# Expert gate/up with token columns as weights and the expert matrix streamed in three rounded terms

### Which function is being tuned?

```python
def moe(h, w_router, b_router, w_gu, b_gu, w_down, b_down):
    logits = (hf @ w_router + b_router).astype(jnp.float32)
    top_logit, top_idx = lax.top_k(logits, TOP_K)
    top_w = jax.nn.softmax(top_logit, axis=-1)
    ...
        gu = xe @ w_gu[e] + b_gu[e]
        gate, up = gu[:, :D_FF], gu[:, D_FF:]
        gate = jnp.minimum(gate, SWIGLU_LIMIT)
        up = jnp.clip(up, -SWIGLU_LIMIT, SWIGLU_LIMIT)
        act = (up + 1.0) * gate * jax.nn.sigmoid(SWIGLU_ALPHA * gate)
        return act @ w_down[e] + b_down[e]
    ...
    y = jax.ops.segment_sum(yb * buf_w[:, None].astype(yb.dtype), buf_tok, num_segments=t)
```

### What does the change do?

Gate/up is done the other way round: the turned tokens (128x96) are the weights and the expert matrix is streamed 512 columns wide into four banks, in three rounded terms. For this ScalarE casts all twelve slots of an expert into four rounded buffers that gate/up and down share (`hi`), and VectorE writes each difference over its slot (`lo`). x is split in the same way. The bias, split into hi and lo rows, is added by a product with a selecting matrix (`sel`) that GpSimd writes for each expert. The norm's gain is now applied ahead of the gather (`xn2`). The output has tokens on the partitions, so the activation runs on 96x1024 tiles, the sigmoid is written to banks 0 and 1, and the result is turned before it is split. On TensorE the order is gate/up of expert n, turn of the next x, down of expert n-1, turn of the activations of n. The loads follow in that order.

```diff
-        xn2 = at("xn2", M + 32, [P, TT, D])
+        xn2 = at("xn2", M + 145, [P, TT, D])
+        gf_row = at("gf_row", M + 4, [P, D])
...
+        lo = [at(f"lo{s}", M + kb, [P, 2 * D], F32R) for s, kb in
+              enumerate([48, 56, 64, 72, 80, 88, 97, 105, 145, 153, 165, 173])]
+        hi = [at(f"hi{i}", M + kb, [P, 2 * D], F32R) for i, kb in enumerate([32, 40, 0, 8])]
...
+        xT_hi = at("xT_hi", M + 117, [P, CT, CAP], F32R)
+        xT_lo = at("xT_lo", M + 120, [P, CT, CAP], F32R)
+        actT_hi = at("actT_hi", M + 123, [P, CT, CAP], F32R)
+        actT_lo = at("actT_lo", M + 126, [P, CT, CAP], F32R)
+        zg = at("zg", M + 129, [P, FF])
+        zu = at("zu", M + 133, [P, FF])
+        yr = at("yr", M + 133, [P, D])
+        b_raw = at("b_raw", M + 137, [2 * NE, 2 * FF])
+        b_gu = at("b_gu", M + 137, [P, 2 * FF], F32R)
+        b_hi = at("b_hi", M + 173, [2 * NE, 2 * FF], F32R)
...
-            def load_expert(n, e):
-                for s in range(SLOTS):
-                    if s == 7:
-                        sp.wait_ge(gu_done, 4 * n)
-                    elif s == 11:
-                        sp.wait_ge(y_done, 2 * n)
-                    else:
-                        sp.wait_ge(slot_used, 10 * (n - 1) + (s + 1 if s < 7 else s))
+            def load_gate_up(n, e):
+                for s in range(GU_SLOTS):
+                    sp.wait_ge(gu_used, GU_SLOTS * (n - 1) + s + 1)
                     load_slot(e, s)
+            def load_down(n, e):
+                for r in range(4):
+                    sp.wait_ge(dn_used, 4 * (n - 1) + r + 1)
+                    load_slot(e, GU_SLOTS + r)
...
+            with sp.Fori(1, NE - 1) as e:
+                load_gate_up(e + 1, e + 1)
+                load_down(e, e)
+            load_down(NE - 1, NE - 1)
...
+            def turn_act(n, c):
+                pe.wait_ge(act_ready, n + 1)
+                pe.wait_ge(xT_lo_ready, c + 2)
+                for kt in range(CT):
+                    tr = nc.tensor.transpose(bank[6 + kt // 4][:, (kt % 4) * CAP:(kt % 4 + 1) * CAP],
+                                             zg[0:CAP, kt * P:(kt + 1) * P], ident[0:CAP, 0:CAP])
+                tr.then_inc(at_done, 1)
+            def gate_up(n, c):
+                pe.wait_ge(sel_ready, n + 1)
+                pe.wait_ge(xT_lo_ready, c + 1)
                 for b in range(4):
-                    mm = gate_up(GU_SLOTS - 2, b)
-                    if b == 3:
-                        mm.then_inc(slot_used, 1)
-                    gate_up(GU_SLOTS - 1, b).then_inc(gu_done, 1)
-                turn_x(c + 1)
-                pe.wait_ge(yr_ready, 2 * n + 2)
+                    nc.tensor.matmul(bank[b][0:CAP, :], sel[:], b_gu[:, b * NCOL:(b + 1) * NCOL],
+                                     start=True, stop=False)
+                for s in range(GU_SLOTS):
+                    pe.wait_ge(gu_lo, GU_SLOTS * n + s + 1)
+                    terms = ((xT_hi, hi[s % 4]), (xT_hi, lo[s]), (xT_lo, hi[s % 4]))
+                    if s < GU_SLOTS - 1:
+                        for a, w in terms:
+                            for b in range(4):
+                                mm = nc.tensor.matmul(bank[b][0:CAP, :], a[:, s, :], w[:, b * NCOL:(b + 1) * NCOL],
+                                                      start=False, stop=False)
+                    else:
+                        for b in range(4):
+                            for i, (a, w) in enumerate(terms):
+                                mm = nc.tensor.matmul(bank[b][0:CAP, :], a[:, s, :], w[:, b * NCOL:(b + 1) * NCOL],
+                                                      start=False, stop=(i == 2))
+                            if b == 1:
+                                mm.then_inc(gate_done, 1)
+                    mm.then_inc(gu_used, 1)
+            def down(n):
+                pe.wait_ge(yr_ready, n + 1)
                 for r in range(4):
-                    pe.wait_ge(dn_lo_ready, 4 * n + r + 1)
-                    pe.wait_ge(act_lo_ready, 4 * n + r + 1)
+                    pe.wait_ge(dn_lo, 4 * n + r + 1)
                     for kk in range(2):
                         kt = 2 * r + kk
-                        for i, (a, w) in enumerate(((act_hi, dn_hi[r]), (act_hi, dn_lo[r]), (act_lo, dn_hi[r]))):
+                        for i, (a, w) in enumerate(((actT_hi, hi[r]), (actT_hi, lo[GU_SLOTS + r]), (actT_lo, hi[r]))):
                             for n2 in range(2):
                                 mm = nc.tensor.matmul(bank[4 + n2][0:CAP, :], a[:, kt, :],
                                                       w[:, kk * D + n2 * NCOL:kk * D + (n2 + 1) * NCOL],
                                                       start=(kt == 0 and i == 0), stop=(kt == CT - 1 and i == 2))
-                                if kt == CT - 1 and i == 2:
-                                    mm.then_inc(y_done, 1)
-                    if r < 3:
-                        mm.then_inc(slot_used, 1)
+                    mm.then_inc(dn_used, 1)
+            def one_pass(n0, c0):
+                gate_up(n0, c0)
+                turn_x(c0 + 1, None)
+                turn_act(n0, c0)
+                with pe.Fori(1, NE) as e:
+                    gate_up(n0 + e, c0 + e)
+                    turn_x(c0 + e + 1, n0 + e)
+                    pe.wait_ge(actT_lo_ready, n0 + e)
+                    down(n0 + e - 1)
+                    turn_act(n0 + e, c0 + e)
+                pe.wait_ge(actT_lo_ready, n0 + NE)
+                down(n0 + NE - 1)
...
+            act.wait_ge(braw_in, 32)
+            nc.scalar.copy(b_gu[0:NE, :], b_raw[0:NE, :])
+            nc.scalar.copy(b_hi[NE:2 * NE, :], b_raw[NE:2 * NE, :]).then_inc(bhi_ready, 1)
...
+            def gate_up_hi(n, slots, first=False, second=False):
+                for s in slots:
+                    act.wait_ge(w_in_s[s], 16 * (n + 1))
+                    if s >= 4:
+                        act.wait_ge(gu_used, GU_SLOTS * n + s - 3)
+                    elif second:
+                        act.wait_ge(gu_used, GU_SLOTS * n + s - 3)
+                    elif not first:
+                        act.wait_ge(dn_used, 4 * (n - 2) + s + 1)
+                    nc.scalar.copy(hi[s % 4][:], wslot[s][:]).then_inc(gu_hi, 1)
+            def down_hi(n, r, last=False):
+                act.wait_ge(w_in_s[GU_SLOTS + r], 16 * (n + 1))
+                if last:
+                    act.wait_ge(dn_used, 4 * (n - 1) + r + 1)
+                else:
+                    act.wait_ge(gu_used, GU_SLOTS * (n + 1) + r + 5)
+                nc.scalar.copy(hi[r][:], wslot[GU_SLOTS + r][:]).then_inc(dn_hi, 1)
+            def sigmoid(n):
+                act.wait_ge(z_ready, n + 1)
+                nc.scalar.activation(banks[0:CAP, 0:2, :].rearrange("p b n -> p (b n)"), zg[0:CAP, :], ACT.Sigmoid,
+                                     scale=ALPHA).then_inc(sg_ready, 1)
+            def x_T_hi(c):
+                act.wait_ge(xt_done, c + 1)
+                nc.scalar.copy(xT_hi[:].rearrange("p (j k) c -> p j (k c)", j=2),
+                               banks[:, 6:8, 0:4 * CAP]).then_inc(xT_hi_ready, 1)
+            def act_T_hi(n):
+                act.wait_ge(at_done, n + 1)
+                nc.scalar.copy(actT_hi[:].rearrange("p (j k) c -> p j (k c)", j=2),
+                               banks[:, 6:8, 0:4 * CAP]).then_inc(actT_hi_ready, 1)
+            def take_y(n, last=False):
+                act.wait_ge(dn_used, 4 * n + 4)
+                act.wait_ge(rows_left, n + 1)
+                act.wait_ge(act_ready, n + (1 if last else 2))
+                nc.scalar.copy(yr[0:CAP, :], banks[0:CAP, 4:6, :].rearrange("p b n -> p (b n)")).then_inc(yr_ready, 1)
+            def one_pass(n0, c0, first):
+                if first:
+                    gate_up_hi(n0, range(2), first=True)
+                x_T_hi(c0)
+                if first:
+                    gate_up_hi(n0, range(2, 4), first=True)
+                else:
+                    for s in range(4):
+                        act.wait_ge(w_in_s[s], 16 * (n0 + 1))
+                        act.wait_ge(dn_used, 4 * (n0 - 1) + s + 1)
+                        nc.scalar.copy(hi[s][:], wslot[s][:]).then_inc(gu_hi, 1)
+                gate_up_hi(n0, range(4, GU_SLOTS))
+                sigmoid(n0)
+                x_T_hi(c0 + 1)
+                gate_up_hi(n0 + 1, range(4), second=True)
+                with act.Fori(1, NE - 1) as e:
+                    act_T_hi(n0 + e - 1)
+                    gate_up_hi(n0 + e, range(4, GU_SLOTS))
+                    for r in range(4):
+                        down_hi(n0 + e - 1, r)
+                    sigmoid(n0 + e)
+                    x_T_hi(c0 + e + 1)
+                    gate_up_hi(n0 + e + 1, range(4))
+                    take_y(n0 + e - 1)
+                act_T_hi(n0 + NE - 2)
+                gate_up_hi(n0 + NE - 1, range(4, GU_SLOTS))
                 for r in range(4):
```

(204 more changed lines are left out.)

107 lines of the change are left out of this document (16 added, 91 removed).

### What does the profiler show before the change?

The page is one execution under the profiler, slowest core; times in us unless marked ns, Lnnn a source line. Parts: engine busy times, 40 slices in busy tenths (PEclk is TensorE's granted clock), DMA queues, the critical chain, the costliest instruction groups (busy, mean ns, idle before and its releaser), DMA issues.

```text
span 1991.3 us, 32606 instructions
## 1 busy us (share of the span) xinstructions
PE 1888.6 (95%) x12553; PEld 1655.0 (83%) x12553; DVE 1091.2 (55%) x1669; ACT 692.0 (35%) x856; POOL 320.8 (16%) x244
## 2 busy tenths in 40 slices
PE   6996867998999999999999999999999999999987
PEld 5884656886868899989998999989998999899956
DVE  3799998467534444444445353545354444444475
ACT  4242432144233342334323332334233432343235
POOL 1067560032000011001211110011110111101000
PEclk9998988999999999999999999999999999999979
DMA  5321222222365989898888989888889888899561
GB/s 176 116 73 53 69 68 74 64 74 74 115 254 193 332 335 330 307 330 344 319 325 315 334 332 320 317 335 333 313 309 344 324 329 306 330 333 323 199 273 42
DMA packets 106177, 484.78 MB, mean 243 GB/s; under 512 B 11208, under 2 KB 12192, under 8 KB 72832
## 3 DMA queue, kind: packets, MB, share of 16 engines
q1 hardware_dynamic: 97712, 463.84, 63.9%
q0 software_dynamic: 8368, 20.50, 3.1%
q10 hardware_dynamic: 64, 0.02, 0.0%
HBM read 476.31 MB, written 16.78 MB: 248 GB/s over the span
## 4 chain that ended last, share of the span: by engine, by line
PE 85%; DVE 12%; ACT 1%; issue 1%; DMA 1%; SPq 0%; POOL 0%; DVEq 0%; ACTq 0%
PE bank L674 46%; PE bank L701 18%; PE bank L488 14%; DVE cv L1196 7%; DVE wlo L1160 2%; PE bank L773 2%; PE bank L663 1%; PE bank L644 1%; PE bank L748 1%; DMA rows<-in_w_dw 1%; PE bank L502 0%; PE bank L561 0%; DVE cv L1313 0%; ACT whi L813 0%; DVE cv L1192 0%
## 5 line engine op out<-in xcount | busy, mean ns | idle before, releaser
L674 PEld LDWEIGHTS bank<-x_T,wslot 128*128 128x128 f32 x8192 | 919.7, 192 | 4.6 <-issue 1.1
L674 PE MATMUL bank<-x_T,wslot 128*128 128x96 f32 x8192 | 919.2, 275 | 0.9 <-DVE x_T L1385 0.9
L1393 DVE TENSOR_TENSOR dn_lo<-wslot,dn_hi 128x2048 fp32r<-128x2048 f32 x128 | 284.8, 2286 | 271.6 <-ACT dn_hi L955 271.6
L1409 DVE TENSOR_TENSOR z<-bank,bexp 128x192 f32<-128x192 f32 x256 | 79.1, 351 | 339.6 <-PE bank L674 334.8
L959 ACT ACTIVATE sg<-z 128x192 f32<-128x192 f32 x128 | 46.5, 363 | 567.7 <-DVE z L1413 567.7
L955 ACT CAST dn_hi<-wslot 128x2048 fp32r<-128x2048 f32 x128 | 235.0, 1896 | 5.4 <-DMA wslot<-in_w_down 4.7
L1196 DVE SCALAR_TENSOR_TENSOR cv<-cin,wdw,cv 128x512 f32<-128x512 f32 x180 | 177.7, 1050 | 0.0
L1119 POOL DMA_INDIRECT y_rows<-yr,idx_s x32 | 30.3, 948 | 910.1 <-ACT yr L968 910.1
L701 PE MATMUL bank<-dn_hi,act_hi 128*96 128x512 f32 x512 | 161.6, 396 | 0.0
L701 PE MATMUL bank<-dn_hi,act_lo 128*96 128x512 f32 x512 | 159.8, 393 | 0.0
L701 PE MATMUL bank<-dn_lo,act_hi 128*96 128x512 f32 x512 | 159.7, 393 | 0.0
(11 more groups left out here) (228 smaller groups left out, 2051.1 us busy)
## 6 DMA issues: line engine op xcount, KB each, us to landing
wslot<-in_w_gu SPq DMA_DIRECT2D x256, 1024.0 KB, 6.5
wslot<-in_w_down SPq DMA_DIRECT2D x128, 1024.0 KB, 6.8
raw<-in_w_in SPq DMA_DIRECT2D x56, 512.0 KB, 3.8
yb<-y_rows SPq DMA_DIRECT2D x4, 2048.0 KB, 11.1
raw<-in_w_ret_out SPq DMA_DIRECT2D x8, 512.0 KB, 3.8
raw<-in_w_conv_out SPq DMA_DIRECT2D x8, 512.0 KB, 3.8
raw<-in_w_o SPq DMA_DIRECT2D x8, 512.0 KB, 3.8
pg_raw<-in_w_ple_gate SPq DMA_DIRECT2D x4, 1024.0 KB, 8.1
```

Of the source, the lines that this page charges most:

```text
L674: mm = nc.tensor.matmul(bank[b][:, i * CAP:(i + 1) * CAP], wslot[s][:, mt * P:(mt + 1) * P], x_T[:, s, :], start=(s == 0 and i == 0), stop ...
L1393: V.tensor_tensor(dn_lo[r][:], wslot[GU_SLOTS + r][:], dn_hi[r][:].bitcast(F32), ALU.subtract).then_inc(dn_lo_ready, 1)
L1409: ins = V.tensor_tensor(zb[:, half], bank[i][:, half * 2 * CAP:(half + 1) * 2 * CAP] .rearrange("p (i c) -> p i c", c=CAP), bb.unsqueeze(2 ...
```

### How fast was the old version?

| quantity | value |
|---|---|
| time, median of 3 runs | 1994.2 us (1994.13 to 1994.35) |
| span of the profiled execution | 1991.3 us |
| TensorE (PE) busy | 1888.6 us, 95% |
| VectorE (DVE) busy | 1091.2 us, 55% |
| ScalarE (ACT) busy | 692.0 us, 35% |
| GpSimd (POOL) busy | 320.8 us, 16% |
| DMA | 484.78 MB, mean 243 GB/s |
| chain that ended last | PE 85%, DVE 12%; gate/up line L674 46%, down line L701 18%, dense line L488 14% |

### Did it help?

The edit saved 6.4% of the run time.

The kernel takes 1866.33 us (median of 4 runs, 1864.83 to 1867.17) against 1994.28 us before: ratio 0.9356, 95% interval 0.9342 to 0.9369.

The account below looks back on a forecast made before the run. The prediction took the transfers to bound the expert loop at 37.4 us a period: 32 x 2.9 = 93 us saved, against about 10 us lost at the ends, from 1994.28 us, giving 1911 us, range 1888 to 1948.

Parts of the forecast that it names:

- TensorE's need: Expert loop: TensorE needs 23.2 us for gate/up, 11.15 for down and 0.8 for each of two turns, 36.0 us per expert.
- VectorE stays below it: Expert loop: VectorE needs some 34.5 us per expert for twelve splits, two smaller differences and four operations, against TensorE's 36.0 us.
- The feared case: Expert loop: waits of each split add 6 us or more to VectorE's 34.5 us, kernel about 2020 us; slower had chance 0.05.
- the transfers take over as the bound: Expert loop: weight loads of 13.2 MB per expert keep the period at 36.7 to 38 us, above TensorE's 36.0 us.
- The term: Expert loop: the period taken under the transfers' limit, 37.4 us, saving 32 x 2.9 = 93 us.
- the costs at the ends: First and last experts: exposed activation, turn and split, first splits and bias preparation cost about 10 us.

### Why was the prediction right on the direction and wrong on the size?

**The main cause.** Gate/up got cheaper on TensorE, which sets the period of the expert loop before and after: 23.13 us an expert for 100 rounded products of 512 columns in place of 28.55 us for 128 full-precision ones of 96 columns, with 0.6 us added for a second turn. That TensorE sets the period after was shown with VectorE relieved (gate/up differences over half a slot): there, leaving out a third of the gate/up products took the kernel from 1865.77 to 1764.60 us. The period fell from 40.32 to 35.49 us, 154.6 us in 32 experts, and 27 us came back at the ends. It is the rounding in three terms that pays: with the turned roles and the new order but full-precision products the kernel took 2111.05 us, 116 us more than before (0.858 us a product against 3 x 0.231 rounded). No run rounded gate/up with the matrix blocks kept as weights, so whether rounding would pay without the turned roles is open. And the order is what lets it pay: with the down stage behind its own expert and all else as changed, the kernel took 2130.95 us, as TensorE then stands idle for 6 us in each expert and runs some 5 us after it at the lower clock.

**Right: TensorE's need.** The prediction took 0.232 us for a product from the down stage and got 23.2 us for gate/up and 36.0 us for the period's work; the trace has 0.2305, 23.13 and 35.49 (the turns took 0.61 us each and not 0.8). The 28.72 us that it read for the old gate/up overlap the next row; from start to start it is 28.55 us, so the gain was 5.4 us and not 5.5.

**Right: VectorE stays below it, and the waits do no harm.** 34.5 us were expected and 33.3 measured. The feared case, each slot's cast, difference and products waiting for each other through four shared buffers until the period passes 40.8 us, did not come (34.5 us and the 6 us of waits that it asked for make 40.5, still above the 40.32 us before): TensorE has no idle time in the loop. With the differences halved (25 us of VectorE work) the kernel took 1865.77 us against 1866.33, so VectorE's load costs nothing here. It is close, though: with a third of the gate/up products left out (7.4 us of TensorE an expert) the kernel took 1874.31 us, because VectorE, and its wait for GpSimd, then held a period of 36.4 us.

**Wrong: "the transfers take over as the bound".** This is the step that failed. The prediction took the transfers, and not TensorE's 36.0 us, to set the period. It read 347 GB/s at a DMA share of 0.99 in the kernel before as the most that the engines can move, and scaled the share of 0.91 to get 36.7 to 38 us. The same engines moved 369 GB/s at a share of 0.97 in the changed kernel, and 400 GB/s at 1.01 with one of the three gate/up products left out and the differences halved (1764.60 us, period 32.55 us). With a third fewer bytes of weights an expert (8.4 MB, not 12.6) the kernel took 1867.23 us, no change, at a share of 0.72 and 250 GB/s. So the share near 1 was no limit: it counts time in which packets are under way, and shares of 0.97 to 1.01 stood beside rates from 347 to 400 GB/s. Why the packets took less time for their bytes was not measured. TensorE held the period in its place, at 35.49 us. The term was too large by 37.4 - 35.49 = 1.9 us, 61 us in 32 experts. The Trainium skill's page "HBM Reference", section "Specifications (TRN2)", says that a core that streams alone measures well above its share of about 358 GB/s, at about 425 GB/s; the 400 GB/s here agree in direction and lie between the two.

**Mis-sized: the costs at the ends.** About 10 us were taken for the first expert's splits, the bias and the last expert's exposed chain. They came to 27 us: 4.5 us ahead of the loop, 19.4 us in its first and last experts, 3.2 us behind it. Ahead of the loop TensorE waited 4.27 us for the split of the first x, after the first gate/up 4.12 us for the split of the next. The chain of the last expert alone left TensorE idle for 8.44 us, and the products right after it took 1.06 us a pair in place of 0.63. This hid part of the first error: 61 us too few saved in the loop, 17 us too few lost at the ends, which leaves 44 of the 45 us between 1911 and 1866 us.

### What carries over to other kernels?

A DMA share near 1 was no bandwidth limit in a kernel that another engine held (347 GB/s at 0.99, then 369 at 0.97 and 400 at 1.01); before it bounds a sum, look for the highest rate at such a share, or run the kernel with the bound engine relieved. A full-precision product of 512 columns cost 0.858 us and three rounded ones 0.69 us, so splitting such a product pays on TensorE if VectorE and ScalarE can carry the casts and differences (here 2.3 and 1.9 us per 1 MB) and if the chain that follows (activation, turn, split) runs behind another expert's products. When several limits lie within a few per cent, take work off one at a time, and then off two. Unchanged times (1867.23 us with fewer bytes, 1865.77 with less VectorE work) cleared the transfers and VectorE, but less work for TensorE, which does hold, gained nothing either (1874.31 us), because VectorE took over at once. Only with VectorE relieved as well did it show (1865.77 to 1764.60 us).

### What did the runs show of the hardware that was not expected?

**VectorE holds up GpSimd's indirect DMA.** Issuing the scatter (an indirect DMA from GpSimd) took 0.947 us in the kernel before (median), 3.465 us after the change, and 9.56 us, up to 19.96, with two gate/up products of the three. With the differences halved it fell back to 0.944 us. From the timelines of the changed kernel and of the one with two products:

```profile
1217.41 8.88 DVE L1529 TENSOR_TENSOR lo<-wslot,hi 128x2048 fp32r<-128x2048 f32 x4
1223.64 3.47 POOL L1231 DMA_INDIRECT y_rows<-yr,idx_s  x1 [11.69 <-ACT yr L1039]
1226.21 0.94 DVE L1521 TENSOR_TENSOR actT_lo<-banks,actT_hi 128x768 fp32r<-128x768 f32 x1
```

```profile
1222.96 19.95 POOL L1231 DMA_INDIRECT y_rows<-yr,idx_s  x1 [11.70 <-ACT yr L1039]
1225.74 0.95 DVE L1521 TENSOR_TENSOR actT_lo<-banks,actT_hi 128x768 fp32r<-128x768 f32 x1
1226.61 8.88 DVE L1529 TENSOR_TENSOR lo<-wslot,hi 128x2048 fp32r<-128x2048 f32 x4
1235.41 6.68 DVE L1534 TENSOR_TENSOR lo<-wslot,hi 128x2048 fp32r<-128x2048 f32 x3
1242.02 1.21 DVE L1541 TENSOR_SCALAR zg<-banks 96x1024 f32<-96x1024 f32 x1
```

Columns are start, duration, engine, line and operation. In the first, the scatter's issue ends at 1227.11, while VectorE reads a bank; in the second it lasts through seven differences back to back, whose two inputs both lie in SBUF, and ends at 1242.91, again while VectorE reads a bank (one at 1225.74, as short as that in the first view, had not ended it, which the traces do not explain). The next activation writes to the buffer from which the scatter reads (`zu` and `yr` lie at one address), so it waited for GpSimd, up to 6.7 us: this lifted that kernel's period from VectorE's 33.3 us of work to 36.4 us. The Trainium skill's page "SBUF — State Buffer", section "Who interferes with whom", says that a VectorE instruction with two SBUF inputs contends with a GpSimd instruction that reads SBUF, and that one with at most one SBUF input (outside the two-port modes) does not. Where the two issues end agrees with it; the read of a bank at 1225.74 that did not end the second does not speak for it. That VectorE's differences lengthen the issue is shown by the run that halved them; that the port is the cause is argued from where the issues end, and no run moved the scatter to another queue.

**The clock after an idle stretch.** With the down stage behind its own expert and 6.05 us of idle time in the expert looked at, TensorE's granted clock read 0.52 in the 5.2 us after it, then 1.00 again. Idle time on TensorE in that loop cost 8.8 us a period (44.31 - 35.49) for 6.05 us of standing still.
